# Twenty-six modulation blocks of an eight-core encoder layer loaded as thirteen pairs of 2 MB

## The diff under test

Blocks 36 to 61 of the 96 are loaded as thirteen pairs. A pair is one transfer of 2 MB: partition p gets rows 2p and 2p+1 of the pair's 256 rows, which are neighbours in memory, so 16 KB in one piece. The pairs use slots 0 to 5 of the ring, two at a time, and the units of the same stage use slots 6 and 7. Around the pairs a load waits by size, with at most 3 MB under way ahead of it in place of two loads. The number of blocks at two places of the stream changes by one. After the dot products the rates of a pair stand in the wrong partitions, and TensorE moves them with four 0/1 matrices (built by GpSimd) into a bank of PSUM, from which VectorE copies them back to `modp`.

```diff
--- before.py
+++ after.py
@@ -56,7 +56,6 @@
 LATE_SLOTS = 2
 SLOTS = RING + LATE_SLOTS
 HI_RING = 4
-UNDER_WAY = 3
 KPH = HALF // NCOL
 GH = KT // KPH
 DH = FT // KPH
@@ -90,7 +89,7 @@
 BEFORE_COLS = (slice(0, HALF), slice(HALF, UNIT))
 LAST_COLS = (slice(0, HALF), slice(HALF, HALF + NCOL), slice(HALF + NCOL, UNIT))
 
-ADA_KV = [0, 4, 4, 4, 4, 4, 4, 4] + [1, 2, 1, 2, 1, 1, 1, 1] + [1] * (GH - 1) + [2]
+ADA_KV = [0, 3, 4, 4, 4, 4, 4, 5] + [1, 2, 1, 2, 1, 1, 1, 1] + [1] * (GH - 1) + [2]
 ADA_Q = 3
 ADA_STEP = [1] * (HEADS + 1)
 ADA_FIRST = 2
@@ -108,6 +107,13 @@
 SPREAD_LAG = 4
 
 
+PAIRED = range(ADA_KDA * KT // 2 + 4, ADA_KDA * KT // 2 + KT + KT - 2, 2)
+PAIRED_COLS = (slice(G1 + 4, G1 + KT), slice(SC2, SC2 + KT - 2))
+SIZE = {"ada": 1, "w": 1, "pair": 2}
+PAIR_SLOTS = 6
+AHEAD, AHEAD_OF_PAIRS = 2, 3
+
+
 def stream_order():
 
     order, ada = [], 0
@@ -115,8 +121,11 @@
         h = 2 * u
         blocks = ADA_KDA if h < H_Q else ADA_Q if h == H_Q else ADA_KV[u - H_VDA // 2] if H_VDA <= h < H_OUT else \
             ADA_FIRST + sum(ADA_STEP) if h == H_OUT else ADA_NORM if h == H_GU else 0
-        order += [("ada", ada + i) for i in range(blocks)]
-        ada += blocks
+        while blocks:
+            kind = "pair" if ada in PAIRED else "ada"
+            order.append((kind, ada))
+            ada += SIZE[kind]
+            blocks -= SIZE[kind]
         order.append(("w", u))
     return order + [("ada", ada + i) for i in range(ADA_LAST)]
 
@@ -126,7 +135,7 @@
 
 def hold(kind, n):
 
-    if kind == "ada":
+    if kind != "w":
         return 1
     return 5 if 2 * n < H_Q else 4 if H_VDA <= 2 * n < H_KNA else 3
 
@@ -138,23 +147,40 @@
     last = [None] * SLOTS
     slots, before, loads = [], [], []
     for pos, (kind, n) in enumerate(STREAM):
-        slot = min(range(SLOTS), key=lambda i: free[i])
+        size = SIZE[kind]
+        choice = range(0, PAIR_SLOTS, size) if size > 1 else range(PAIR_SLOTS, RING) if kind == "w" and H_VDA <= 2 * n < H_KNA else range(SLOTS)
+        slot = min(choice, key=lambda i: max(free[i:i + size]))
         slots.append(slot)
-        before.append(last[slot])
+        before.append([last[i] for i in range(slot, slot + size)])
         loads.append(slots.count(slot))
-        free[slot], last[slot] = pos + hold(kind, n), pos
+        for i in range(slot, slot + size):
+            free[i], last[i] = pos + hold(kind, n), pos
     return slots, before, loads
 
 
+def landed_before():
+
+    waits = []
+    for pos in range(len(STREAM)):
+        near = {STREAM[p][0] for p in range(max(pos - AHEAD, 0), pos + 1)}
+        room, first = AHEAD_OF_PAIRS if "pair" in near else AHEAD, pos - 1
+        while first >= 0 and room >= SIZE[STREAM[first][0]]:
+            room -= SIZE[STREAM[first][0]]
+            first -= 1
+        waits.append(first)
+    return waits
+
+
 SLOT, BEFORE, LOADS = ring_plan()
+LANDED = landed_before()
 W_POS = {n: i for i, (kind, n) in enumerate(STREAM) if kind == "w"}
-ADA_POS = {n: i for i, (kind, n) in enumerate(STREAM) if kind == "ada"}
+ADA_POS = {n + j: i for i, (kind, n) in enumerate(STREAM) if kind != "w" for j in range(SIZE[kind])}
 
 
 def bias_pos():
 
-    for pos, before in enumerate(BEFORE):
-        if before is not None and STREAM[before][0] == "w" and 2 * STREAM[before][1] + 2 >= H_KNA:
+    for pos, earlier in enumerate(BEFORE):
+        if any(b is not None and STREAM[b][0] == "w" and 2 * STREAM[b][1] + 2 >= H_KNA for b in earlier):
             return pos
 
 
@@ -216,6 +242,7 @@
         h_own = at(store_at, "h_own", 4096, KT * P, F32R)
         y_q = at(store_at, "y_q", 9728, 2 * NCOL)
         row_of = at(store_at, "row_of", 9728, 2 * P)
+        block_of = at(store_at, "block_of", 10240, 4 * P)
         f_parts = at(store_at, "f_parts", 0, FT * P, F32R)
         y_gate, y_up = at(store_at, "y_gate", 5632, 2 * NCOL), at(store_at, "y_up", 6656, 2 * NCOL)
         silu, f_full = at(store_at, "silu", 7680, 512), at(store_at, "f_full", 8192, 512)
@@ -272,6 +299,7 @@
         own_made, rest_made = sem("own_made"), sem("rest_made")
         k_kept, k_kept_v, yq_kept, q_folded, q_kept = sem("k_kept"), sem("k_kept_v"), sem("yq_kept"), sem("q_folded"), sem("q_kept")
         v_kept, kna_kept, vna_kept = sem("v_kept"), sem("kna_kept"), sem("vna_kept")
+        blocks_zeroed, blocks_made, mod_sorted, mod_kept = sem("blocks_zeroed"), sem("blocks_made"), sem("mod_sorted"), sem("mod_kept")
         rows_zeroed, rows_made, bias_spread, bias_ready = sem("rows_zeroed"), sem("rows_made"), sem("bias_spread"), sem("bias_ready")
         scored, shifted, exped, rinv_made, diag_made = \
             sem("scored"), sem("shifted"), sem("exped"), sem("rinv_made"), sem("diag_made")
@@ -343,6 +371,19 @@
 
             return late_halves[:, 2 * h:2 * h + 2]
 
+        def selector(t, r):
+
+            return block_of[:, (2 * t + r) * P:(2 * t + r + 1) * P]
+
+        def paired(ap, cols, t):
+
+            return ap[:, cols].rearrange("p (n t) -> p n t", t=2)[:, :, t]
+
+        def sorted_at(i, t):
+
+            first, cols = 32 * i + 16 * t, PAIRED_COLS[i]
+            return bank(6, (cols.stop - cols.start) // 2, first)
+
         def bias_rows(w):
 
             return row_of[:, w * P:(w + 1) * P]
@@ -385,17 +426,21 @@
         def _(sp):
             def load(pos):
                 kind, n = STREAM[pos]
-                if pos >= UNDER_WAY:
-                    landed(sp, pos - UNDER_WAY)
-                if BEFORE[pos] is None and SLOT[pos] >= RING:
+                if LANDED[pos] >= 0:
+                    landed(sp, LANDED[pos])
+                if BEFORE[pos][0] is None and SLOT[pos] >= RING:
                     sp.wait_ge(w_used, H_OUT)
-                if BEFORE[pos] is not None:
-                    before, m = STREAM[BEFORE[pos]]
-                    if before == "ada":
-                        sp.wait_ge(ada_done, m + 1)
-                    else:
-                        sp.wait_ge(w_used, 2 * m + 2)
-                if kind == "ada":
+                for earlier in BEFORE[pos]:
+                    if earlier is not None:
+                        before, m = STREAM[earlier]
+                        if before == "w":
+                            sp.wait_ge(w_used, 2 * m + 2)
+                        else:
+                            sp.wait_ge(ada_done, m + SIZE[before])
+                if kind == "pair":
+                    first = ADA_ORDER[n]
+                    src = w_ada[first:first + 2].rearrange("b p c -> (b p) c").rearrange("(p r) c -> p (r c)", r=2)
+                elif kind == "ada":
                     src = w_ada[ADA_ORDER[n]]
                 elif 2 * n < H_OUT:
                     src = w_in[n]
@@ -413,7 +458,7 @@
                     for i, cols in enumerate(LAST_COLS):
                         sp.dma_start(slot(pos, cols.start, cols.stop - cols.start), src[:, cols]).then_inc(last_in[i], 16)
                     return
-                sp.dma_start(slot(pos), src).then_inc(raw_in[SLOT[pos]], 16)
+                sp.dma_start(slot(pos, 0, SIZE[kind] * UNIT), src).then_inc(raw_in[SLOT[pos]], 16)
 
             for i in range(4):
                 sp.dma_start(xh[:, 4 * i * S:4 * (i + 1) * S], x[i]).then_inc(x_in[i], 16)
@@ -560,6 +605,16 @@
                 last.then_inc(scored, 1)
 
 
+
+            def sort_mod():
+
+                pe.wait_ge(blocks_made, 4)
+                pe.wait_ge(kna_kept, HEADS)
+                pe.wait_ge(ada_done, PAIRED.stop)
+                for i, cols in enumerate(PAIRED_COLS):
+                    for t in range(2):
+                        pe.matmul(sorted_at(i, t), selector(t, 0), paired(modp, cols, 0), start=True, stop=False)
+                        pe.matmul(sorted_at(i, t), selector(t, 1), paired(modp, cols, 1), start=False, stop=True).then_inc(mod_sorted, 1)
 
             for g in range(2):
                 pe.wait_ge(rest_made, 2)
@@ -581,6 +636,8 @@
                     last.then_inc(w_used, 1)
                     if n in SPREAD_AT:
                         spread_bias(SPREAD_AT.index(n))
+                    if g and i == 0:
+                        sort_mod()
                     if g and i in (GH - 3, GH - 2):
                         pe.wait_ge(vna_kept, 2)
                         scores(i - (GH - 3))
@@ -625,6 +682,7 @@
                     weigh(a - 1)
             weigh(HEADS - 1)
             pe.wait_ge(o_sq, 1)
+            pe.wait_ge(mod_kept, 4)
             pe.matmul(bank(6), ones[:, :], sq_da[:, :], start=True, stop=True).then_inc(o_summed, 1)
             turn_probs(HEADS)
             scores(HEADS + 2)
@@ -1034,8 +1092,9 @@
 
             def dot(i):
 
-                landed(dve, ADA_POS[i])
-                block, b = slot(ADA_POS[i]), ADA_ORDER[i]
+                pos = ADA_POS[i]
+                landed(dve, pos)
+                block, b = slot(pos, (i - STREAM[pos][1]) * UNIT), ADA_ORDER[i]
```

(12 more changed lines are left out.)

## What the kernel has to compute

```python
cs = jax.nn.silu(c)
mod = cs @ w_ada[layer] + b_ada[layer]          # 2048 x 12288
sh1, sc1, g1, sh2, sc2, g2 = jnp.split(mod, 6, axis=-1)
h = rms_norm(x, norm1_g[layer]) * (1 + sc1[:, None]) + sh1[:, None]
proj = h @ w_in[layer]
...   # neighbourhood attention and differential attention give na_o and da_o
mix = jnp.concatenate([na_o, da_o], axis=-1) @ w_out[layer]
x = x + g1[:, None] * mix
h2 = rms_norm(x, norm2_g[layer]) * (1 + sc2[:, None]) + sh2[:, None]
ff = (jax.nn.silu(h2 @ w_gate[layer]) * (h2 @ w_up[layer])) @ w_down[layer]
x = x + g2[:, None] * ff
return rms_norm(x, final_g)
```

## Where the time went without the edit

| | before |
|---|---|
| median of 3 runs | 941.06 us |
| the profiled execution | 941.92 us |
| its span on the slowest core | 940.1 us |
| spans of the 8 cores | 935.7 to 940.1 us |
| PE, DVE, ACT, POOL busy | 83%, 82%, 50%, 3% |
| transfers of the core | 313.03 MB, 333 GB/s |
| transfers of `w_ada` of 1 MB, median from issue to landing | 93, 9.4 us |

### One profiled run, no edit

The page is one execution under the profiler, slowest core; times in us unless marked ns, Lnnn a source line. Parts: engine busy times, 40 slices in busy tenths (PEclk is TensorE's granted clock), DMA queues, the critical chain, the costliest instruction groups (busy, mean ns, idle before and its releaser), DMA issues.

```text
span 940.1 us, 9082 instructions; the slowest of 8 cores (935.7 to 940.1 us)
## 1 busy us (share of the span) xinstructions
PE 784.7 (83%) x3228; PEld 569.9 (61%) x3228; DVE 771.3 (82%) x831; ACT 472.4 (50%) x559; POOL 32.3 (3%) x40
## 2 busy tenths in 40 slices
PE   5488889889788899997899799887888878877785
PEld 1366667567676789875676566555555555554463
DVE  5999999878777587779889799887888788887886
ACT  5121214760111123442378787776767667766663
POOL 1000001000000030000004200000000000000000
PEclk9987888879877788899899899999999999999988
DMA  9999999999999999999999999999999999999996
GB/s 279 340 341 340 331 333 343 337 336 341 341 329 341 341 332 333 339 345 328 329 325 348 344 336 339 344 345 325 343 345 344 329 342 343 342 332 333 344 335 202
DMA packets 44209, 313.03 MB, mean 333 GB/s; under 512 B 4866, under 2 KB 5507, under 8 KB 6403
## 3 DMA queue, kind: packets, MB, share of 16 engines
q1 hardware_dynamic: 44160, 312.44, 98.3%
q10 hardware_dynamic: 4, 0.01, 0.0%
HBM read 311.91 MB, written 0.52 MB: 332 GB/s over the span
## 4 chain that ended last, share of the span: by engine, by line
DMA 97%; PE 1%; DVE 1%; SPq 0%; issue 0%; ACT 0%; DVEq 0%
DMA raw<-in_w_ada 32%; DMA raw<-in_w_gu 23%; DMA raw<-in_w_in 15%; DMA raw<-in_w_down 12%; DMA late_raw<-in_w_gu 6%; DMA raw<-in_w_out 5%; DMA late_raw<-in_w_down 3%; DMA late_raw<-in_w_ada 1%; DVE late_raw L1330 0%; PE PS L750 0%; SPq L419 0%; PE PS L445 0%; DVE w_lo L1032 0%; SPq L416 0%; PE PS L453 0%
## 5 line engine op out<-in xcount | busy, mean ns | idle before, releaser
L766 ACT ACTIVATE w_hi<-raw 128x1024 fp32r<-128x1024 f32 x332 | 336.7, 1052 | 338.4 <-DMA raw<-in_w_in 240.0
L1032 DVE TENSOR_TENSOR w_lo<-raw,w_hi 128x1024 fp32r<-128x1024 f32 x332 | 395.4, 1227 | 97.1 <-ACT w_hi L766 96.1
L1039 DVE CUSTOM_DVE_ANT_0 raw<-raw,cs 128x2048 f32<-128x2048 f32 x92 | 210.5, 2303 | 14.9 <-DMA raw<-in_w_ada 14.5
L445 PE MATMUL PS<-w_hi,h 128*128 128x512 f32 x352 | 157.2, 447 | 43.6 <-DVE w_lo L1032 31.5
L445 PEld LDWEIGHTS PS<-w_hi,h 128*128 128x128 f32 x352 | 66.9, 190 | 111.3 <-DVE w_lo L1032 64.5
L446 PE MATMUL PS<-w_lo,h 128*128 128x512 f32 x280 | 112.3, 401 | 0.0
L445 PE MATMUL PS<-w_hi,f_parts 128*128 128x512 f32 x172 | 79.0, 459 | 26.8 <-DVE w_lo L1032 22.1
L475 PE MATMUL PS<-Hs,w_hi 128*128 128x512 f32 x128 | 58.0, 453 | 25.9 <-DVE w_lo L1032 25.9
L1032 DVE TENSOR_TENSOR late_lo<-late_raw,w_hi 128x1024 fp32r<-128x1024 f32 x58 | 68.6, 1222 | 12.7 <-ACT w_hi L766 12.2
L445 PEld LDWEIGHTS PS<-w_hi,f_parts 128*128 128x128 f32 x172 | 34.6, 201 | 57.3 <-DVE w_lo L1032 37.8
L513 PE MATMUL PS<-w_hi,Hs 128*128 128x512 f32 x128 | 57.0, 445 | 14.7 <-DVE w_lo L1032 14.7
(11 more groups left out here) (188 smaller groups left out, 1043.3 us busy)
## 6 DMA issues: line engine op xcount, KB each, us to landing
raw<-in_w_ada SPq DMA_DIRECT2D x93, 1024.0 KB, 9.4
raw<-in_w_gu SPq DMA_DIRECT2D x70, 1024.0 KB, 9.3
raw<-in_w_in SPq DMA_DIRECT2D x48, 1024.0 KB, 9.2
raw<-in_w_down SPq DMA_DIRECT2D x36, 1024.0 KB, 9.4
late_raw<-in_w_gu SPq DMA_DIRECT2D x18, 1024.0 KB, 9.1
raw<-in_w_out SPq DMA_DIRECT2D x13, 1024.0 KB, 9.1
late_raw<-in_w_down SPq DMA_DIRECT2D x8, 1024.0 KB, 9.3
xh<-in_x SPq DMA_DIRECT2D x4, 1024.0 KB, 11.9
```

The costliest lines, as they stand in the source:

```text
L445: pe.matmul(bank(b), stationary(k), hi, start=k == 0, stop=False)
L766: act.activation(w_hi[:, hi_half(n)], raw_half(n), ACT.Copy).then_inc(hi_made, 1)
L1032: dve.tensor_tensor(lo_half(n), raw_half(n), w_hi[:, hi_half(n)].bitcast(F32), ALU.subtract)\
L1039: dve.tensor_tensor_reduce(block, block, cs[:, :], 1.0, 0.0, ALU.mult, ALU.add, modp[:, b:b + 1]).then_inc(ada_done, 1)
```

## A guess before measuring

The prediction took the weight stream to bound the kernel where the change acts. Its terms summed as 941.1 - 0.6 + 0.1 = 940.6 us, with a range of 937.5 to 943.0 us.

## Measured

Run time went up by 0.71%.

The changed kernel takes 949.12 us, the median of 4 runs (945.02 to 951.86), against 941.21 us before in the same comparison. The ratio is 1.0071, with a 95% interval of 1.005 to 1.0093, so it is slower by 0.7%. Executions in the slower of the chip's two states (the cores of one die at a clearly lower clock and over 1% longer) are in none of the ratios and means. The profiled execution was one of the quicker ones: 945.02 us, with a span of 943.2 us on core 6.

A forecast was written before the change was run, and what follows sets the result against it.

The forecast's parts named there:

- What bounds the kernel: Stretch of the 26 blocks, 200 to 305 us: bound by the weight stream at 337 GB/s, only its rate can pay.
- The rate with longer rows: Stretch of the 26 blocks: half to one per cent more rate, bringing 0.4 to 0.8 us, all on the path.
- Slots and landing: Two slots left for weight units and the pairs' coarser landing cost the stream nothing or a few tenths.
- The sort: Eight small matmuls and four copies where TensorE is nearly full: about 1.6 us of TensorE, stream nothing or tenths.
- The road to slower that it named: Before the output projection: TensorE some 3 us further behind, queue dry for 3 us, 944 us; slower chance 0.19.

## Afterwards

### Why the prediction was wrong

The main cause is the row length. On one chip, 2 MB pairs in rows of 8 KB took 1.0001 of the time before (0.9984 to 1.0019), and the same pairs in rows of 16 KB, both without the sort, took 1.0035 (1.0023 to 1.0047). That is some 3 us of the 5 that the whole change cost there (1.0050). The rates agree in all comparisons, on three chips at least: from 200 to 375 us the five traces with rows of 16 KB have a mean of 332.2 to 334.9 GB/s, the six with rows of 8 KB 335.6 to 338.4. The forecast was 940.6 us with 937.5 to 943.0 us as its range; 949.12 us were measured.

The row length is not all of it. On a second chip the 2 MB pairs in rows of 8 KB took 1.0037 (1.002 to 1.0054), and the pairs' slots and waits with single blocks of 1 MB took 1.0033 (1.0018 to 1.0047). That cost of some 3 us has no shown cause, and how much of it is in the 8 us of the result is not known.

- **What bounds the kernel.** The forecast said that the stream of transfers bounds it, and that only its rate could pay. This held: transfers make up 97% of the chain of work that ended last before the change and 94% after it, and the slowdown shows as a rate in the stretch of the pairs, 333.5 GB/s against 337.9 from 200 to 375 us. The Trainium skill, page "HBM Reference", section "Specifications (TRN2)", says that two cores share a memory domain and gives each about 358 GB/s. The measured rate is lower: from 600 to 900 us the kernel before runs at 337 to 340 GB/s on each of the eight cores, and the measurement decides.
- **The rate with longer rows: the step that failed.** The forecast gave rows of 16 KB 0.5 to 1% more rate in the stretch and took 0.6 us off. It had seen that the engines show no gap, so that a row has little cost to save; but it had no term at all for a longer row doing harm. The measured term has the other sign: 8 KB of the stretch's traffic took 0.5 to 0.7% more engine time than with 8 KB rows (387.6 to 389.7 ns in the comparison that gave the result, 387.7 to 390.4 ns in a later one), and the busy share of the transfer engines fell by 0.2 to 0.8% (0.999 to 0.991 and 0.997 to 0.995). Together that is 1 to 1.3% less rate (337.9 to 333.5 and 337.2 to 334.0 GB/s). In the later one the mean core took 939.9 us with the whole change, 939.3 us without the sort, and 937.6 us with rows of 8 KB and no sort. The Trainium skill, page "Perfetto Trace Analysis", section "DMA Optimizations", says that larger transfers use the memory's bandwidth better and names steps up to 8 KB. In this case transfers of 2 MB in place of 1 MB, both in rows of 8 KB, brought nothing (1.0001), and rows of 16 KB in place of 8 KB gave some 1% less rate.
- **The slowest core.** The forecast treated the kernel as one core. The loss is uneven: in one execution the cores ran at 327 to 339 GB/s in the stretch, and with 8 KB rows on the same chip at 336 to 338. The time is that of the slowest of eight. So a mean loss of 2.0 us (939.9 against 937.9 us) became 4.2 us on the last core (944.1 against 939.9 us), and where 949.12 us were measured the last core had a mean of 946.8 us. This term was missing, and it is half of the 4.2 us.
- **Slots and landing.** The forecast said that two slots for weight units and the coarser landing cost the stream a few tenths at most, since 3 to 4 MB stay under way. On one chip this held, although the profile seems to contradict it with 55 us of waits for slots. With 8 KB rows those waits are as long (25.1 us for dot products, 19.9 us for TensorE) and the ratio is 1.0001. Leaving one of the eight slots empty in the old kernel gave 0.998. Cutting TensorE's work in the stage to a third took its waits away and left the ratio at 1.0053. But on the chip of that last run the slots and waits, without long rows and sort, had 1.0033, so that there the term was some 3 us and not a few tenths, although the rate in the stretch was that of the kernel before (337.9 GB/s).
- **The sort.** The forecast priced it at 1.6 us of TensorE and nearly nothing for the stream. The matmuls ran within 2 us, near that price. Whether they cost the kernel anything is open: 1.0050 with them, 1.0035 without, on one chip, with overlapping intervals.
- **The road to slower that it named.** It expected the queue to run dry before the output projection because TensorE's slots came free too late, 944 us. The direction came out, but not the mechanism, and that the 945.7 us of the later comparison are near its figure is luck: the transfers lost rate in the stretch of the pairs, with a landing and not a slot as the last wait of nearly every load that waited. The transfers do stand still later, from 525 to 550 us, on cores whose granted clock was about 0.7 from 425 to 475 us, and the kernel before has that on one core too (301 GB/s after a clock of 0.72).

What stays open: why 16 KB rows leave some engines idle and some cores slow, why the pairs' slots and waits cost 3 us on one chip and nothing on another, and how much of the 4 us by which the median of the result lies above its profiled execution (949.12 against 945.02 us) is the same unevenness and how much the clock.

### What to carry to other kernels

When a stream already keeps the transfer engines full, as here at a share of 1.00, longer rows have little left to save and may cost something, and a transfer's shape should be tested alone, with everything else of the change held still, before a sort or a slot plan is built around it. Long waits of the issuing queue are no cost by themselves: see whether the landing wait behind them ends later anyway, and whether the rate of the window fell. On several cores that do the same work, compare the spread of their rates as well as the mean, since the slowest of them is the time. Compare a variant with its parent on one chip, and repeat that on a second: the same kernel had 1.0001 on one and 1.0037 on another.

### What the hardware showed that was not expected

- Rows of 16 KB moved no faster than rows of 8 KB: 775 ns a packet against 2 x 386 ns in the kernel with 8 KB rows on the same chip, at a DMA share of 0.995 instead of 0.997 (0.991 instead of 0.999 in the comparison that gave the result).
- The same kernel with 2 MB pairs in 8 KB rows had the ratio 1.0037 (1.002 to 1.0054) on one chip and 1.0001 (0.9984 to 1.0019) on another. On the first of them six cores were granted 0.73 to 0.83 of the clock from 425 to 500 us, and the three at 0.73 then moved 309 to 317 GB/s from 500 to 550 us, the other three 336 to 347.
- With a third of TensorE's work in the value stage its granted clock from 200 to 305 us was lower, 0.68 on the slowest core with TensorE busy for 41 of 105 us, against 0.83 and 0.87 on the slowest cores before and after the change, busy for 91 and 87 us.
